# Rotary partner rows by SBUF-to-SBUF transfers instead of matmuls with a constant, in a fused transformer layer

### What does this kernel compute?

```python
def rope(t, positions):
    half = t.shape[-1] // 2
    inv = ROPE_THETA ** (-jnp.arange(half, dtype=jnp.float32) / half)
    ang = positions.astype(jnp.float32)[:, None, :, None] * inv
    cos, sin = jnp.cos(ang), jnp.sin(ang)
    tf = t.astype(jnp.float32)
    t1, t2 = tf[..., :half], tf[..., half:]
    return jnp.concatenate([t1 * cos - t2 * sin, t2 * cos + t1 * sin], axis=-1).astype(t.dtype)
# reference(), in short:
h = rms_norm(x, norm_mix)
sb_q, sb_k, sb_v, d_q, d_k, d_v, g_sb, g_diff = split(h @ w_in)
o_sb = stick_breaking_attention(sb_q, sb_k, sb_v)
o_diff = differential_attention(rope(q1), rope(q2), rope(k1), rope(k2), d_v, lam)
x = x + (sigmoid(g_sb) * (o_sb @ w_up_sb) + sigmoid(g_diff) * (o_diff @ w_up_diff)) @ w_out
x = x + memory_cross_attention(...)
x = x + moe_ffn(...)          # top 4 of 32 experts
return rms_norm(x, norm_final)
```

### What does the change do?

The constant permutation and its four matmuls (two for q, two for k) go, and with them a semaphore and the use of bank 6 there. SyncE instead issues four transfers of 32 partitions x 4 KB for q behind the load of unit 6, and four for k behind the load of unit 7; they copy each row of `raw` to the partner's place in `dqk`, and VectorE reads the partner there, then writes the result over it. The sign sits in the frequencies: the first 32 rows of each head have a negative one, so the sine is negative there (the cosine does not change). VectorE waits once for q and once for k for the transfers' semaphore.

```diff
-C_ID, C_ONE, C_NTRI, C_NONE, C_ROT, C_STRI, C_SLOT, C_DMASK = (P * i for i in range(8))
-C_IOTA = 8 * P
+C_ID, C_ONE, C_NTRI, C_NONE, C_STRI, C_SLOT, C_DMASK = (P * i for i in range(7))
+C_IOTA = 7 * P
@@ constants()
-    for m in range(P):
-        if m % HEAD < HEAD // 2:
-            c[m + HEAD // 2, C_ROT + m] = -1.0
-        else:
-            c[m - HEAD // 2, C_ROT + m] = 1.0
...
-    c[:, C_INV] = np.float32(10000.0) ** (-(p % half).astype(np.float32) / np.float32(half))
+    c[:, C_INV] = (np.where(p % HEAD < half, -1.0, 1.0).astype(np.float32)
+                   * np.float32(10000.0) ** (-(p % half).astype(np.float32) / np.float32(half)))
@@ SyncE, behind the load of unit n
+                if n in (6, 7):
+                    u = (U_DQ, U_DK)[n - 6]
+                    sp.wait_ge(bank0_read, use(u) + 1)
+                    sp.wait_ge(bank1_read, use(u) + 1)
+                    half = HEAD // 2
+                    for r in range(4):
+                        other = r + 1 - 2 * (r % 2)
+                        sp.dma_start(dqk[half * r:half * r + half, n - 6, :, :],
+                                     raw[half * other:half * other + half, n - 6, :, :]
+                                     ).then_inc(rot_in[n - 6], 16)
@@ TensorE
-            def rotate(n, g):
-
-                if n or g:
-                    pe.wait_ge(rot_read, 2 * n + g)
-                else:
-                    pe.wait_ge(gain_ready, 1)
-                pe.wait_ge((bank0_read, bank1_read)[g], use((U_DQ, U_DK)[n]) + 1)
-                pe.matmul(bank[6][:, :], cst[:, C_ROT:C_ROT + P],
-                          raw[:, n, 2 * g:2 * g + 2, :].rearrange("p c t -> p (c t)"),
-                          start=True, stop=True).then_inc(rot_full, 1)
@@
-                if n in (4, 5):
-                    rotate(n - 4, 0)
                 if 4 <= n < 8:
                     sb_values(n - 4)
                 if 3 <= n < 7:
                     sb_after(n - 3)
                 if 2 <= n < 6:
                     sb_scores(n - 2)
-                if n in (4, 5):
-                    rotate(n - 4, 1)
@@ VectorE, rotary(n, g)
+                if g == 0:
+                    dve.wait_ge(rot_in[n], 16 * 4)
...
-                rot = bank[6][:, :].rearrange("p (c t) -> p c t", c=2)
+                rot = dqk[:, n, 2 * g:2 * g + 2, :]
                 dve.tensor_tensor(rtmp[:, 0], raw[:, n, 2 * g:2 * g + 2, :], cos2, ALU.mult)
-                dve.wait_ge(rot_full, 2 * n + g + 1)
                 link(dve.tensor_tensor(rtmp[:, 1], rot, sin2, ALU.mult))
```

More of the change, by code:

```diff
@@ L279, in layer @@
         tile0_full, bank0_read, bank1_read = sem("tile0_full"), sem("bank0_read"), sem("bank1_read")
-        rot_full, rot_read = sem("rot_full"), sem("rot_read")
+        rot_in, rot_read = [sem(f"rot_in{n}") for n in range(2)], sem("rot_read")
         z_full, soft_ready, l_ready, l_masked = (
```

### Where does the old version spend its time?

One profiled execution on the slowest core, in us unless ns is written; L12 is line 12 of the kernel. 1 busy time (PEld: TensorE's weight loads), 2 busy tenths in 40 slices (PEclk: granted clock), 3 DMA queues, 4 the chain that ended last, 5 costly groups with the idle time before them and its releaser, 6 DMA issues.

```text
span 1278.5 us, 15834 instructions
## 1 busy us (share of the span) xinstructions
PE 1255.8 (98%) x6457; PEld 610.7 (48%) x6457; DVE 423.1 (33%) x779; ACT 289.5 (23%) x474; POOL 19.5 (2%) x27
## 2 busy tenths in 40 slices
PE   8999999999899999999999999999999999999997
PEld 7988998988533333333333333333333333333332
DVE  5556657654322222222222222222222222222223
ACT  4787464554310100000010010000001001000002
POOL 1010002000000000000000000000000000000000
PEclk9999999999999999999999999999999999999999
DMA  8533335585699999999999999999999999999984
GB/s 288 203 133 132 133 133 197 205 322 186 252 428 386 424 427 429 425 428 429 429 428 428 430 429 428 428 430 429 429 428 429 428 430 428 427 430 426 429 357 165
DMA packets 56069, 454.43 MB, mean 355 GB/s; under 512 B 5494, under 2 KB 9756, under 8 KB 31452
## 3 DMA queue, kind: packets, MB, share of 16 engines
q1 hardware_dynamic: 56028, 453.84, 86.0%
HBM read 452.78 MB, written 1.05 MB: 355 GB/s over the span
## 4 chain that ended last, share of the span: by engine, by line
PE 93%; DVE 3%; ACT 1%; issue 1%; DMA 1%; SPq 0%
PE bank L909 35%; PE bank L936 18%; PE bank L481 6%; PE bank L483 6%; PE bank L482 6%; PE bank L870 5%; PE bank L899 5%; PE bank L853 4%; PE bank L926 2%; PE bank L863 2%; PE bank L882 2%; DVE ring_split L1318 1%; DMA scr<-in_lambda_k 1%; PE bank L888 1%; PE bank L766 0%
## 5 line engine op out<-in xcount | busy, mean ns | idle before, releaser
L909 PE MATMUL bank<-ring,scr 128*64 128x512 f32 x2048 | 451.5, 594 | 0.0
L909 PEld LDWEIGHTS bank<-ring,scr 128*64 128x64 f32 x2048 | 144.4, 137 | 298.0 <-issue 298.0
L936 PE MATMUL bank<-ring,scr 128*64 128x512 f32 x1008 | 228.2, 595 | 0.0
L1690 DVE TENSOR_TENSOR xs<-bank,xs 128x512 f32<-128x512 f32 x128 | 82.4, 686 | 387.6 <-PE bank L870 387.6
L1221 ACT ACTIVATE scr<-scr 128x512 f32<-128x512 f32 x32 | 20.2, 630 | 568.4 <-DVE scr L1713 568.4
L936 PEld LDWEIGHTS bank<-ring,scr 128*64 128x64 f32 x1008 | 69.7, 137 | 130.4 <-issue 126.8
L1318 DVE TENSOR_TENSOR ring_split<-ring,ring_split 128x1024 fp32r<-128x1024 f32 x88 | 106.4, 1221 | 47.6 <-ACT ring_split L990 46.7
L990 ACT ACTIVATE ring_split<-ring 128x1024 fp32r<-128x1024 f32 x88 | 92.5, 1058 | 73.5 <-PE bank L483 65.6
L481 PE MATMUL bank<-hT_split,ring_split 128*128 128x256 f32 x320 | 91.0, 284 | 0.0
L483 PE MATMUL bank<-hT_split,ring_split 128*128 128x256 f32 x320 | 89.9, 281 | 0.0
L482 PE MATMUL bank<-xn_split,ring_split 128*128 128x256 f32 x320 | 89.8, 281 | 0.0
(11 more groups left out here) (251 smaller groups left out, 1060.6 us busy)
## 6 DMA issues: line engine op xcount, KB each, us to landing
ring<-in_w_gate_up SPq DMA_DIRECT2D x128, 2048.0 KB, 14.9
ring<-in_w_down SPq DMA_DIRECT2D x63, 2048.0 KB, 16.0
ring<-in_w_in SPq DMA_DIRECT2D x9, 2048.0 KB, 8.0
ring<-in_w_mem_kv SPq DMA_DIRECT2D x4, 2048.0 KB, 8.1
ring<-in_w_out SPq DMA_DIRECT2D x2, 2048.0 KB, 8.3
ring<-in_w_mem_q SPq DMA_DIRECT2D x2, 2048.0 KB, 8.4
ring<-in_w_mem_o SPq DMA_DIRECT2D x2, 2048.0 KB, 8.4
ring<-in_w_in SPq DMA_DIRECT2D x4, 512.0 KB, 7.2
```

What stands on the lines that cost most here:

```text
L909: ins = pe.matmul(bank[k // 2][SLOTS * (k % 2):SLOTS * (k % 2) + SLOTS, :], xe[:, (j + 1) % 2, 2 * (q % 2) + r, q // 2, :], w[:, r, HALF * ...
L936: ins = pe.matmul(bank[2][SLOTS * h:SLOTS * h + SLOTS, :], actT[:, P * r + SLOTS * q:P * r + SLOTS * q + SLOTS], w[:, r, HALF * h:HALF * h ...
L1690: ins = dve.tensor_tensor(part, bank[b + h][:, :], part, ALU.add)
```

### What were the times without the change?

| what | value |
|---|---|
| time, median of 3 (range) | 1280.91 us (1279.52 to 1282.88) |
| the profiled execution, span | 1278.5 us |
| TensorE (PE) busy | 1255.8 us, 98% |
| VectorE (DVE) busy | 423.1 us, 33% |
| ScalarE (ACT) busy | 289.5 us, 23% |
| DMA engines' mean busy share by the queue | 86% |
| chain that ended last | PE 93%, DVE 3%, ACT 1%, issue 1%, DMA 1% |
| `raw` loads' neighbours: loads of units 6 and 7 (2 MB) issued | 68.08 and 82.3 us |
| 2 MB dense load, issue to landing | 8.0 us |
| second half of raw q, raw k copied out of PSUM by VectorE, until | 68.9 and 83.5 us |
| granted TensorE clock, 400 to 1200 us | 1.00 of full |

### What did the forecast say?

The prediction took TensorE to bound the kernel from end to end; 2 x 0.95 + 2 x 1.16 = 4.2 us off 1280.9 gave 1276.7 us. It predicted 1276.8 us, with a range of 1275.2 to 1279.6 us.

### What happened to the run time?

The kernel needs nearly the same time, 0.4% less.

| kernel | median us (range) | ratio to before, 95% interval |
|---|---|---|
| before | 1281.64 (1279.52 to 1282.88), 4 runs | 1 |
| changed | 1276.29 (1274.45 to 1276.87), 4 runs | 0.996 (0.9947 to 0.9973) |

The medians are 5.35 us apart; the ratio with its interval says 5.1 us, between 3.5 and 6.8. The profiled executions are 4.1 us apart (spans 1278.5 and 1274.4).

What follows compares the result with a forecast made beforehand.

Steps and rivals of the forecast that it cites:

- The first term: First matmul of each rotation pair, ahead of the next call on TensorE: costs 0.95 us, two of them 2 x 0.95.
- The second term: Second matmul of each pair, between the scores and the next unit: 1.71 against 0.55 us, so 1.16 us, twice.
- The forecast of over 0.3%: Whole kernel: faster by over 0.3%, chance 0.52; 1276.7 us lay just beyond that bound.
- The expert stage: Expert stage: loads wait for TensorE (300.4 us in one group), so it starts and ends earlier by the whole 4.2 us.
- The transfers: Transfers for q and k beside the path: about 15 us for q's 512 KB, 18 us for k's, before VectorE needs them.
- The strongest way to the other side: Transfers queue over 20 us, VectorE stalls, TensorE waits some 5 us each for q and k: 1287 us; slower, chance 0.06.
- The other fear: Part of the saving becomes waits for the softmax chain on ScalarE and VectorE, leaving 2 to 3 us; within 0.3%, chance 0.42.

### Why was the prediction right?

**The cause.** The change takes four 128x128 by 128x512 float32 matmuls from TensorE, which is busy for 98% of the span and bounds the kernel there. The prediction said that what leaves TensorE there leaves the path, and it did. The four stood behind units 4 and 5 (a unit is one 2 MB block of the dense weights). From the last matmul of unit 4 to the second of unit 6 the trace has 23.00 us before and 19.07 us after; with four matmuls of the same shape put back, that wait for nothing and feed nobody, it has 22.50 us, and the kernel takes 1281.2 us, the time of before (ratio 1.0004, 0.9995 to 1.0014). So 3.43 us of the gain is TensorE's time for the matmuls. The other 0.50 us is waiting ahead of two of them: they started 0.53 and 0.63 us after the matmul in front, where one that waits for nothing starts 0.32 us after it; the profile names VectorE for 0.24 us of it.

**That nothing else fills TensorE's time.** The prediction saw hardly a gap in TensorE's work around the four matmuls. With sixteen free ones there the stretch grew by 13.73 us over the changed kernel, 0.86 us for each as with four, and the kernel took 1291.1 us. There is no slack in the stretch.

**The size.** The prediction summed 2 x 0.95 and 2 x 1.16 us to 4.2 us; the stretch gave 3.93. The first term, for the matmul ahead of the values, was too large: it took the distance from the start of a matmul to the start of the next call, 0.95 us, as the cost. But a call does not follow directly without it either: from the last projection matmul to the values it is still 0.21 us behind unit 4, against 1.07 with the rotation between them, so that the matmul cost 0.86 us. The second term, for the matmul between the scores and the next unit, was taken against the same transition without a rotation (0.55 us) and came within 0.1 us: 1.15 us behind unit 5, 1.06 behind unit 4. Comparing with a transition that lacks the operation is the safer way. The four together are 0.86 + 1.06 + 0.86 + 1.15 = 3.93 us. That the measured median, 1276.3 us, lies 0.5 us from the forecast 1276.8 is in part luck: the medians are 5.35 us apart, more than the sum or the stretch, and the kernel before ran 0.7 us above the 1280.9 us that the forecast started from. The forecast of over 0.3%, held as little more than even, was as close as that: 3.93 us is 0.31% of the span, and the measured 0.4% has the spread of the runs in it.

**The expert stage.** The prediction let the whole gain pass through the expert stage, since the loads there wait for TensorE. The trace agrees: the first expert load behind the dense part is issued 4.07 us earlier, the largest group of the queue's waits for TensorE is 300.4 us in 63 waits in both, and from the start of unit 6 to the end the spans are 1173.5 and 1173.6 us. The question was worth asking, since the DMA queue moves some 428 GB/s there in both (400 to 1200 us).

**The transfers.** They were forecast as free, with 15 us and more between issue and need. They need most of 8 us, and land 5 us and more before VectorE comes to them. The 2 MB load ahead of them in the queue takes 8.3 us and lands just before them, so that most of their 8 us is likely the load's; no run issued them without it. Without any transfer the stretch is the same 19.06 us.

**The strongest way to the other side** was that late transfers stall VectorE and with it TensorE, by 5 us for each of q and k. With the transfers issued one 2 MB load later VectorE did wait 8.26 and 3.81 us, but TensorE lost nothing: 1276.0 us. VectorE had been idle for ScalarE's results later in the same stage and used that time up; the next unit's split was put off by 3 us and was still in time. So that alternative was priced as if VectorE had no idle time, and was much too dear. The other fear, that a part of the gain turns into waits for the softmax chain and leaves 2 to 3 us, did not come true either: no such wait stands in the list of TensorE's waits.

**What stays open.** The medians are 5.35 and 4.95 us apart in two comparisons, and the stretch explains 3.93. The ratios with their intervals (3.5 to 6.8 and 2.6 to 5.6 us) hold 3.93. With the constant's columns kept the time was the same (1277.15 against 1277.30 us), so that the size of the constants and the moved addresses are not the source. The likely source of what is beyond 3.93 is the clock: runs whose mean granted clock was the same are 3.9 to 4.0 us apart (for instance, at 0.995, 1278.1 us for five runs of the kernel before and 1274.2 for three runs of the changed kernel with its transfers one load later), and a run of the changed kernel took 1273.3 us at 0.996 and 1278.7 at 0.991. The last matmul of unit 4 starts anywhere between 81.56 and 83.05 us in eight profiled executions, which do the same work up to there, in no order with the kernels. The two latest, 82.61 and 83.05 us, had a granted clock of 0.69 and 0.75 from 10 to 20 us, the other six 0.83 or 0.84; what spreads those six over 0.9 us was not found. Whether the kernels differ in the clock that they are granted, or drew it by chance, and whether a fraction of a microsecond beside the 3.93 is real, was not settled.

### What carries over to other kernels?

Where TensorE is busy without gaps, even a small matmul with a constant, used only to move rows between partitions, costs its full time on the path. A transfer within SBUF does the same beside it, if data is ready one queue slot ahead of its need. Price such an operation against the same transition without it, and count an in-order engine's later idle time before calling a stall of it dear. For changes of a few microseconds read the stretch in the trace, whose 19.06 to 19.07 us came back in five executions, or compare runs of equal mean granted clock, rather than the difference of medians.

### What did the runs show of the hardware?

- One 128x128 by 128x512 float32 matmul at the full granted clock takes 0.86 us in a row of them, in two records. The Trainium skill, page "TensorE: Matmul & The Clock Gate", section "Back-to-back issue gap", gives about 216 ns for an isolated matmul with 512 columns at full clock and 131 ns for one in a stream; the 0.86 us measured here for one float32 call is four times the first.
- VectorE's multiplication by the sine took 0.68 us with the partner in PSUM, for all four halves. With the partner in SBUF it took 0.69 us in the first half and 0.89 in the other three in the changed kernel, and the same without any transfers, so that the transfers are not the cause. In every trace those of 0.89 us started while GpSimd was at work (in the changed kernel one at 93.86 us, with GpSimd from 93.41 to 94.21). With four free matmuls the third half started before GpSimd (102.89 against 103.23 us) and took 0.68 us. With the partner in PSUM one that started beside GpSimd (94.97 us, GpSimd from 94.53 to 95.32) took 0.68 us as well. No run took GpSimd's work away, so that a cause is not shown.
- A 128 KB transfer within SBUF landed 7.4 to 8.0 us after its issue, close to the 2 MB load issued just before it on the same queue (8.3 us).
